# LayerNorm root by Newton steps, first scores ahead of the last normalisation, three score bank pairs, weight scaling on GpSimd

### What is the reference?

```python
h = modulate(rms_norm(x, g_norm1), sh1, sc1)           # mod = silu(c) @ w_mod + b_mod, six parts
hc = modulate(rms_norm(ctx, g_norm1), csh1, csc1)
q, k, v, a, g = jnp.split(h @ w_in, SPLITS, axis=-1)
k_c, v_c = ...                                         # the same weights, from hc
y_na = neighbourhood_attention(q, k, v, k_c, v_c, key_tok, bias)   # one softmax over window + 256 context keys
u = depthwise_conv(a * sigmoid(g), conv_w, conv_b)     # width 31
mu = mean(u); xc = u - mu; var = mean(xc * xc)         # LayerNorm over 512 channels
y_cv = silu(xc * rsqrt(var + EPS) * ln_g + ln_b)
x = x + gt1 * (concat([y_na, y_cv]) @ w_out)
h2 = modulate(rms_norm(x, g_norm2), sh2, sc2)
x = x + gt2 * ((silu(gate) * val) @ w_down)            # gate, val = split(depthwise_conv3(h2 @ w_up))
return rms_norm(x, g_final)
```

### Which lines change?

Five things change together. (1) LayerNorm's root is made by VectorE alone: an integer guess from the bits of the variance and three Newton steps of three operations each, in three schedule steps `convr`; ScalarE's `Sqrt` goes, VectorE's `reciprocal` too. (2) The guard that held `convt` back in the last group goes, and the first two `qprep` and `qk` steps stand ahead of what is left of the convolution steps; the wait of the scores for all LayerNorm work moves from head 0 to head 2. The last block has four `tm` buffers of its own, and its four `Silu` come after head 3 (`convy`). (3) The scores rotate over three bank pairs, (0,1), (2,3), (6,7), which the modulation matmuls share. (4) The transposes of a normalised query tile are made in two halves, in the free columns of the banks of `pv` (4 and 5). (5) `wscale` moves from VectorE to GpSimd. One `memset` also writes 32-bit words in place of 16-bit ones.

```diff
@@ schedule()
-            if g < len(GROUPS) or not (conv and conv[0] and conv[0][0] == "convt"):
-                out += [x for x in conv[:1] if x]
-                conv = conv[1:]
+            out += [x for x in conv[:1] if x]
+            conv = conv[1:]
...
-                    conv += [("conv", b, c) for c in range(4)] + [("convs", b), ("convr", b)] + [("convt", b, c) for c in range(4)]
+                    conv += [("conv", b, c) for c in range(4)] + [("convs", b)] + [("convr", b, i) for i in range(3)] + [("convt", b, c) for c in range(4)]
...
-    out += [x for x in conv if x]
+    out += [("qprep", 0), ("qprep", 1), ("qk", 0), ("qk", 1)] + [x for x in conv if x]
     out += [("modload", 0), ("modload", 1)]
     mods = [("mod", k) for k in range(len(MODS))] + [("modB",)]
-    out += [("qprep", 0), ("qprep", 1), ("qk", 0), ("qk", 1)]
...
+        if n == 3:
+            out += [("convy", NCB - 1, c) for c in range(4)]
...
-    return [("pv", m)] + ([("ynorm", qt, h // 4)] if h in (3, 7) else []) + ([("yfin", qt - 1)] if h == 2 and qt else [])
+    return ([("pv", m)] + ([("ynorm", qt, h // 4)] if h in (3, 7) else []) + ([("yfin", qt - 1, 1)] if h == 2 and qt else [])
+            + ([("yfin", qt, 0)] if h == 6 else []))
@@ banks
-        def qk_banks(n):
-            return ((0, 1), (2, 3))[n % 2]
+        AUSES = [step for step in ORDER if step[0] in ("qk", "mod")]
+        def att_banks(use):
+            n = AUSES.index(use)
+            pair = (0, 2, 6)[n % 3]
...
@@ TensorE, qk
-                        q.wait_ge(v_ln, LN * NCB)
...
-                    q.wait_ge(a_ex, n - 1)
+                    if emptier is not None:
+                        q.wait_ge(emptier, count)
...
+                    if n >= 2:
+                        q.wait_ge(v_ln, LN * NCB)
@@ TensorE, yfin
-                    tps = PS[6].bitcast(BF16)
-                    for c in range(4):
-                        mm = T.transpose(tps[:, c * 128:(c + 1) * 128], on[qt % 2][:, c * 128:(c + 1) * 128], ident[:])
+                    tps = PS[4 + half].bitcast(BF16)
+                    for c in range(2):
+                        mm = T.transpose(tps[:, 520 + c * 128:648 + c * 128], on[qt % 2][:, (2 * half + c) * 128:(2 * half + c + 1) * 128], ident[:])
@@ ScalarE
-                elif kind == "convs":
...
-                    A.activation(rsd[:, 0:n], rsd[:, 0:n], AF.Sqrt, bias=epsT[:, 0:1]).then_inc(a_rsd, 1)
-                elif kind == "convt":
+                elif (kind == "convt" and step[1] < NCB - 1) or kind == "convy":
...
@@ VectorE, convs and convr
+                    V.tensor_scalar(rsd[:, 0:n], rsd[:, 0:n], EPS, None, ALU.add).then_inc(v_ln, 1)
...
+                    V.tensor_scalar(tm[1].bitcast(I32)[:, 0:n], rsd.bitcast(I32)[:, 0:n], -0.5, 1597463007.0,
+                                    ALU.mult, ALU.add).then_inc(v_ln, 1)
...
-                    V.reciprocal(rsd[:, 0:n], rsd[:, 0:n]).then_inc(v_ln, 1)
...
+                    V.tensor_tensor(tm[0][:, 0:n], tm[1][:, 0:n], tm[1][:, 0:n], ALU.mult).then_inc(v_ln, 1)
...
+                    V.scalar_tensor_tensor(tm[0][:, 0:n], tm[0][:, 0:n], -0.5, rsd[:, 0:n], ALU.mult, ALU.mult).then_inc(v_ln, 1)
...
+                    V.scalar_tensor_tensor(root[:, 0:n], tm[0][:, 0:n], 1.5, tm[1][:, 0:n], ALU.add, ALU.mult).then_inc(v_ln, 1)
@@ wscale, from VectorE to GpSimd
-                    V.tensor_tensor(wout[:, kc, o:o + 256], wout[:, kc, o:o + 256], gt1b[:, o:o + 256], ALU.mult).then_inc(v_ws, 1)
+                    G.tensor_tensor(wout[:, kc, o:o + 256], wout[:, kc, o:o + 256], gt1b[:, o:o + 256], ALU.mult).then_inc(g_ws, 1)
```

More of the change, by code:

```diff
@@ L8 @@
 BF16 = mybir.dt.bfloat16
+I32 = mybir.dt.int32
 AF = mybir.ActivationFunctionType
@@ L167, in schedule @@
             out += [("load", 0)]
-    out += pv_steps(NQ * 8 - 1) + [("yfin", NQ - 1)]
+    out += pv_steps(NQ * 8 - 1) + [("yfin", NQ - 1, 1)]
     assert not mods
@@ L324, in build @@
         r = Region(U4_LO, HI)
+        tmL = [sb(r, f"tmL{i}", [128, CN], F32) for i in range(4)]
+        r = Region(U4_LO, HI)
         wmS = sb(r, "wmS", [128, 8, 2 * D], BF16)
@@ L397, in build @@
             sem("a_" + n) for n in ("c", "cr", "ssq", "q", "sg", "v", "etab")]
-        a_cvb, a_sqb, a_rsd, a_yc, a_ex, a_ssq2, a_std2, a_xn2, a_hh = [
-            sem("a_" + n) for n in ("cvb", "sqb", "rsd", "yc", "ex", "ssq2", "std2", "xn2", "hh")]
+        a_cvb, a_sqb, a_yc, a_ex, a_ssq2, a_std2, a_xn2, a_hh = [
+            sem("a_" + n) for n in ("cvb", "sqb", "yc", "ex", "ssq2", "std2", "xn2", "hh")]
         a_gl, a_vl, a_v2, a_sl, a_ssq3 = [sem("a_" + n) for n in ("gl", "vl", "v2", "sl", "ssq3")]
@@ L402, in build @@
             sem("v_" + n) for n in ("init", "mod", "A1", "A2", "gt", "xn", "hm", "h", "k", "u", "kc", "vc")]
-        v_w4, v_ln, v_ws, v_qb, v_q0, v_pb, v_rec, v_on, v_yT = [
-            sem("v_" + n) for n in ("w4", "ln", "ws", "qb", "q0", "pb", "rec", "on", "yT")]
+        v_w4, v_ln, v_m2, v_qb, v_q0, v_pb, v_rec, v_on, v_yT = [
+            sem("v_" + n) for n in ("w4", "ln", "m2", "qb", "q0", "pb", "rec", "on", "yT")]
         v_h20, v_xh, v_xm, v_rst2, v_hm2, v_h2, v_ds = [sem("v_" + n) for n in ("h20", "xh", "xm", "rst2", "hm2", "h2", "ds")]
         v_g1, v_gl, v_vl, v_dn, v_fin = [sem("v_" + n) for n in ("g1", "gl", "vl", "dn", "fin")]
-        g_ms, g_rst, g_qb, g_va, g_hid, g_ms3, g_rst3 = [
-            sem("g_" + n) for n in ("ms", "rst", "qb", "va", "hid", "ms3", "rst3")]
+        g_ms, g_rst, g_ws, g_qb, g_va, g_hid, g_ms3, g_rst3 = [
+            sem("g_" + n) for n in ("ms", "rst", "ws", "qb", "va", "hid", "ms3", "rst3")]
         ORDER = schedule()
@@ L439, in build, with tm_of @@
         CBANK = (4, 5, 6, 7)
-        LN = 12
+        def tm_of(b, c):
+            return tmL[c] if b == NCB - 1 else tm[c % 2]
+        LN = 22
         def tm_done(b, c):
-            return LN * b + 4 + 2 * c + 2
+            return LN * b + 14 + 2 * c + 2
         def h_buf(g):
@@ L450, in last_read_h @@
             return p_v, NTH[("v", GROUPS[g][0] + GROUPS[g][1] - 1)]
-        def qk_banks(n):
-            return ((0, 1), (2, 3))[n % 2]
+        AUSES = [step for step in ORDER if step[0] in ("qk", "mod")]
+        def att_banks(use):
+            n = AUSES.index(use)
+            pair = (0, 2, 6)[n % 3]
+            if n < 3:
+                return pair, None, 0
+            kind, k = AUSES[n - 3]
+            if kind == "qk":
+                return pair, a_ex, k + 1
+            return (pair, v_gt, k + 1) if k < NGATE else (pair, v_m2, k - NGATE + 1)
         def down_banks(t):
@@ L498, in pe @@
                     q.wait_ge(d_wm[k % 2], 16 * (k // 2 + 1))
+                    b0, emptier, count = att_banks(step)
+                    if emptier is not None:
+                        q.wait_ge(emptier, count)
                     if k < NGATE:
                         q.wait_ge(a_cr, 1)
-                        q.wait_ge(v_gt, k)
                         for kc in range(8):
-                            mm = T.matmul(PS[7][:, 0:256], crep[:, kc, :], w[:, kc, :], start=(kc == 0), stop=(kc == 7))
+                            mm = T.matmul(PS[b0][:, 0:256], crep[:, kc, :], w[:, kc, :], start=(kc == 0), stop=(kc == 7))
                         mm.then_inc(p_row, 1)
                     else:
-                        q.wait_ge(v_gt, NGATE)
                         for sub in range(2):
-                            col = 2 * ((k - NGATE) * 2 + sub)
                             for kc in range(8):
-                                mm = T.matmul(PS[7][:, col:col + 2], w[:, kc, sub * 128:(sub + 1) * 128], ccb[:, kc, :],
+                                mm = T.matmul(PS[b0][:, 2 * sub:2 * sub + 2], w[:, kc, sub * 128:(sub + 1) * 128], ccb[:, kc, :],
                                               start=(kc == 0), stop=(kc == 7))
@@ L580, in pe @@
                     kts, nl, _ = keys_of(qt)
-                    hc, b0 = h // 2, qk_banks(n)[0]
+                    hc = h // 2
+                    b0, emptier, count = att_banks(step)
                     if n == 0:
-                        q.wait_ge(v_ln, LN * NCB)
                         q.wait_ge(v_vc, 2)
@@ L604, in pe @@
                     q.wait_ge(v_on, 2 * qt - 1 + h // 4)
+                    q.wait_ge(v_yT, 2 * qt - 1 + h // 4)
                     for j in range(nl + 2):
@@ L609, in pe @@
                 elif kind == "yfin":
-                    qt = step[1]
-                    q.wait_ge(v_on, 2 * qt + 2)
-                    q.wait_ge(v_yT, qt)
-                    tps = PS[6].bitcast(BF16)
-                    for c in range(4):
-                        mm = T.transpose(tps[:, c * 128:(c + 1) * 128], on[qt % 2][:, c * 128:(c + 1) * 128], ident[:])
+                    qt, half = step[1:]
+                    q.wait_ge(v_on, 2 * qt + half + 1)
+                    tps = PS[4 + half].bitcast(BF16)
+                    for c in range(2):
```

(66 more changed lines are left out.)

### Where does the old version spend its time?

How to read it: one execution, slowest core, us unless ns; L and a number is a source line. 1 busy time by engine, 2 the same in 40 slices (tenths; PEclk the granted TensorE clock), 3 DMA queues, 4 the chain that set the end, 5 groups by cost and what they waited for, 6 DMA issues and landing times.

```text
span 1037.6 us, 19876 instructions; the slowest of 8 cores (1025.3 to 1037.6 us)
## 1 busy us (share of the span) xinstructions
PE 872.6 (84%) x6746; PEld 496.6 (48%) x6820; DVE 686.6 (66%) x1042; ACT 552.9 (53%) x876; POOL 357.0 (34%) x399
## 2 busy tenths in 40 slices
PE   0279999887646688687997999999999999999993
PEld 0234444344325577674554555555555555555541
DVE  4345465463436589563797887876866866876786
ACT  1022443435357688684756555555555555555663
POOL 3012023020211111200002665664655655654673
PEclk9999999999977899989998999999999999999996
DMA  9996144240562955912430507006007007000223
GB/s 170 170 203 155 51 111 95 57 111 2 123 126 35 133 68 77 131 26 82 142 102 21 92 2 122 1 11 112 1 1 122 1 1 122 2 1 1 82 82 162
DMA packets 57027, 80.74 MB, mean 78 GB/s; under 512 B 4449, under 2 KB 41569, under 8 KB 56930
## 3 DMA queue, kind: packets, MB, share of 16 engines
q0 software_dynamic: 40512, 41.75, 26.5%
q1 hardware_dynamic: 16418, 37.73, 12.0%
HBM read 99.38 MB, written 8.39 MB: 104 GB/s over the span
## 4 chain that ended last, share of the span: by engine, by line
PE 62%; DVE 11%; DMA 9%; ACT 8%; issue 7%; POOL 1%; another core or an unknown queue 0%; DVEq 0%; ACTq 0%; POOLq 0%; SPq 0%
PE psbig L668 13%; PE psbig L675 13%; PE psbig L689 13%; PE psbig L481 11%; DMA sb_wm<-w_mod 4%; DMA sb_wmS<-w_mod 3%; PE psbig L636 3%; ACT sb_pT L757 3%; PE psbig L564 3%; PE psbig L596 2%; DVE sb_xm L1014 1%; DVE sb_pT L941 1%; DMA sb_bst<-btab 1%; DVE sb_gl L1002 1%; ACT sb_gl L792 1%
## 5 line engine op out<-in xcount | busy, mean ns | idle before, releaser
L1090 POOL TENSOR_TENSOR sb_vl<-sb_vl,sb_v 128x410 f32<-128x410 f32 (+1 forms) x110 | 120.8, 1098 | 283.6 <-DVE sb_vl L1008 283.6
L668 PE MATMUL psbig<-sb_h2T,sb_wupg 128*128 128x412 bf16 (+1 forms) x880 | 172.3, 339 | 1.1 <-DVE sb_gl L1005 1.1
L689 PE MATMUL psbig<-sb_wdn,sb_hid 128*128 128x512 bf16 x663 | 161.2, 384 | 12.3 <-POOL sb_hid L1097 9.1
L675 PE MATMUL psbig<-sb_h2T,sb_wupv 128*128 128x412 bf16 (+1 forms) x880 | 171.1, 337 | 0.0
L481 PE MATMUL psbig<-sb_hT,sb_win 128*128 128x512 bf16 (+3 forms) x655 | 135.0, 360 | 25.2 <-ACT sb_sg L724 4.8
L1097 POOL TENSOR_TENSOR sb_hid<-sb_sl,sb_vl 128x410 bf16<-128x410 f32 (+1 forms) x110 | 133.0, 1209 | 23.1 <-POOL sb_vl L1090 22.8
L757 ACT ACTIVATE sb_pT<-psbig 128x896 bf16<-128x896 f32 (+1 forms) x136 | 117.3, 903 | 36.2 <-PE psbig L596 33.6
L792 ACT ACTIVATE sb_gl<-psbig,sb_fcb,sb_fcw 128x410 f32<-128x410 f32 (+1 forms) x110 | 75.8, 689 | 102.8 <-PE psbig L668 102.8
L668 PEld LDWEIGHTS psbig<-sb_h2T,sb_wupg 128*128 128x128 bf16 x880 | 86.2, 98 | 75.6 <-issue 3.3
L1014 DVE TENSOR_TENSOR sb_xm<-psbig,sb_xm 128x1024 f32<-128x1024 f32 x96 | 116.0, 1216 | 6.8 <-PE psbig L689 6.8
L675 PEld LDWEIGHTS psbig<-sb_h2T,sb_wupv 128*128 128x128 bf16 x880 | 86.0, 98 | 67.3 <-issue 0.2
(11 more groups left out here) (128 smaller groups left out, 1191.3 us busy)
## 6 DMA issues: line engine op xcount, KB each, us to landing
sb_xt<-x SPq DMA_DIRECT2D x19, 512.0 KB, 4.9
sb_wm<-w_mod POOLq DMA_DIRECT2D x16, 512.0 KB, 7.8
sb_xr<-x SPq DMA_DIRECT2D x16, 512.0 KB, 3.7
out<-sb_xm SPq DMA_DIRECT2D x16, 512.0 KB, 2.6
sb_wupg<-w_up POOLq DMA_DIRECT2D x4, 1024.0 KB, 11.4
sb_wupv<-w_up POOLq DMA_DIRECT2D x4, 1024.0 KB, 15.5
sb_wdn<-w_down POOLq DMA_DIRECT2D x4, 1024.0 KB, 19.6
sb_bst<-btab SPq DMA_DIRECT2D x8, 448.0 KB, 8.1
```

The source lines that it names most:

```text
L668: mm = T.matmul(PS[bg][:, 0:no + 2], wupg[s][:, kc, i * 128:(i + 1) * 128], h2T[:, kc, o0:o0 + no + 2], start=(kc == 0), stop=(kc == 7))
L675: mm = T.matmul(PS[bg + 1][:, 0:no + 2], wupv[s][:, kc, i * 128:(i + 1) * 128], h2T[:, kc, o0:o0 + no + 2], start=(kc == 0), stop=(kc == 7))
L689: mm = T.matmul(PS[b0 + half][:, :], hid[:, i, t * 128:(t + 1) * 128], wdn[s][:, i, half * 512:(half + 1) * 512], start=(i == 0), stop=(i ...
L1090: G.tensor_tensor(vl[k][:, 0:no], vl[k][:, 0:no], v2[k][:, 0:no], ALU.add).then_inc(g_va, 1)
```

### How fast was the old version?

| | |
|---|---|
| the profiled execution's own time | 1038.63 us |
| its span, slowest core (cores 1025.3 to 1037.6) | 1037.6 us |
| busy: TensorE / VectorE / ScalarE / GpSimd | 872.6 / 686.6 / 552.9 / 357.0 us |
| front stage | 0 to 317.6 us |
| attention stage, 136 heads | 317.6 to about 477 us |
| exponential of one head, 128x896 (L757), mean | 903 ns |
| multiplication of one head with the bias table (L941), mean of a piece | 447 ns |
| GpSimd product of 128x410 elements, bf16 out (L1097), mean | 1209 ns |

### What did the forecast say?

Between heads it took ScalarE as the floor, about 0.9 us a head, with VectorE busy 30.67 of 34 us from 384 to 418 us. Gains of 4 + 1 + 6.5 - 1.5 = 10 us gave 1028 us, between 1015 and 1038.

### What happened to the run time?

Change in run time: +0.62%.

The changed kernel took 1046.12 us (median of 5 runs, lowest 1042.55; the kernel before, on the same chips, 1038.77). The ratio to the kernel before is 1.0062, with a 95% interval of 1.0034 to 1.0089: slower, by 0.62% or 6.4 us, where 1028 us was forecast. Two of the five runs, 1166.84 and 1171.95 us, were slow ones, with the granted clock of one die at 0.80 to 0.82 where it is 0.96 otherwise, and the ratio is taken from the other three (1042.55, 1044.16 and 1046.12 us). The profiled execution has a span of 1045.1 us on its slowest core (cores 1033.5 to 1045.1).

A forecast was written before the change was run, and what follows sets the result against it.

The forecast's parts named there:

- The step that failed: Attention heads 28 to 83: scaling moved to GpSimd and a third bank pair cut 1.08 to 0.98 us each, 5.5 us off.
- nothing comes off there: From 418 to 446 us, and near 340 us, heads wait for modulation weights: no gain.
- 4 us off: Front stage's last group: block 3's matmuls fill TensorE's gaps and its LayerNorm moves behind longer projections, 4 us gained.
- 1.5 us back: Four earlier blocks: VectorE's added 4 us in each makes TensorE wait for banks, 1.5 us lost.
- I take 1 us off: TensorE's 21.2 us idle before the heads: earlier table exponentials, against head 2's 7 us and Silu's 5.5 us; 1 us gained.
- The way to the other side: Added VectorE chains hold the projection banks, 3 us a block; head 2 and Silu outweigh the tables' gain: 1043 us.

### Why was the prediction wrong?

**The main cause.** The change lost 6 us, and not the 10 us gain that was forecast, because it moved the 32 products that scale w_out from VectorE to GpSimd. There GpSimd's products held up VectorE's multiplication of the exponentials with the bias table. With this move undone and all else as changed, the kernel took 1031.4 us (ratio to before 0.9939, where before took 1037.7); with this move alone made, the kernel before took 1053.6 us (1.0156). In the changed kernel 36 of the 136 heads took 52.1 us where they had taken 38.3, and a multiplication of 0.49 us took up to 5.18 us:

- VectorE's multiplication reads two operands from SBUF and waits while GpSimd reads SBUF. All 110 multiplications that overlapped a product by over 0.1 us took longer than usual (at least 626 ns). With the scaling back on VectorE and memsets, which only write, in its place on GpSimd, none did (longest 494 ns, 99 overlapped a memset).
- It can wait for a whole run of GpSimd instructions: up to eight passed inside one multiplication. Of the 110, 83 waited for only one or two and cost 3.6 us a core; 26 waited for four to eight and cost 11.0 us. What decides between the two stays open. With the products held back by a wait per head the longest multiplication fell to 2.32 us and the kernel took 1036.7 us.
- TensorE has nothing to do in such a wait, and behind it its granted clock was lower. It stood idle for 5.19 us beside the multiplication of 5.18 us; then the granted clock was 0.50 of full speed (1.2 GHz) from 396.4 to 398.0 us, and a head's five score matmuls took 0.72 us where they had taken 0.44 at 1.00 (2.4 GHz). In 371 to 417 us the mean granted clock was 0.78 on core 0, where it had been 1.00 before. How much of the loss is this clock's was not separated.

**The step that failed.** The forecast took 5.5 us off the 56 heads 28 to 83, from 1.08 to 0.98 us each, because VectorE gives 13.4 us of scaling to GpSimd and a third bank pair is there. It put no price on the products once they were on GpSimd. GpSimd did have idle time (6.85 of 34 us busy from 384 to 418 us). Idle time of an engine says nothing on what its instructions do to a neighbour's. VectorE was rid of 13.4 us, but its multiplications grew by 15.2 us a core in heads 48 to 84, in lumps. The third bank pair gave nothing that can be seen: heads 27 to 48, where no scaling runs, took 29.0 us before and 29.0 us with all changes but the move; heads 111 to 135 took 21.6 and 21.5 us. (It came together with the halved transposes, and was not tried without them.) The 56 heads took 66.5 us before, 81.9 in the changed kernel and 66.8 with the move undone: in place of a gain of 5.5 us this term was a loss of 15.4 us, of which all but 0.3 us came with the move. What VectorE's relief would be worth without the contention no run shows.

**The heads that wait for modulation weights, "nothing comes off there".** Right. Heads 84 to 111 took 36.6 us before, 35.9 in the changed kernel and 36.0 with the move undone, though they began 7.9 us later than before in the one and 6.8 us earlier in the other.

**The last projection group, "4 us off", and "1.5 us back" for the added VectorE work.** The forecast had the matmuls of a convolution block fill the gaps of the last projections, and the longer LayerNorm chains of VectorE cost TensorE some waits. The two together, a gain of 2.5 us, were near: the last projection matmul ended at 292.9 us before and at 289.3 in the changed kernel (median over the cores), 3.6 us earlier. The added VectorE chains did not hold TensorE: in 100 to 230 us, on the slowest cores, TensorE was busy 127.2 of 130 us where it had been 123.0, with 8.9 us more of VectorE work, and the other cores show the same (126.0 to 127.2, for 121.3 to 124.4). How the 3.6 us divide between the two terms was not tried.

**"I take 1 us off" between the projections and the heads.** Right in kind, wrong in size: it gave 4.4 us. From the last projection matmul to head 6 it took 28.6 us before and 24.2 in the changed kernel. Head 2 did wait for LayerNorm, 8.91 us where 7 were forecast, and the four Silu with their tables took 5.2 us, for 5.5. What was mis-sized is how much sooner all of it begins. The first exponential of the bias tables came at 276.3 us instead of 287.9 and the last ended at 290.1 instead of 307.6, so that heads 0 and 1 began at 294.5 instead of 315.8. Part of this is order: the exponentials no longer queue behind the last block's convolution and its square root. And part is the tables' own loads, to which the forecast gave no term: on the slowest core the eight loads took a median of 8.1 us from issue to landing before and 5.0 in the changed kernel, and ScalarE waited 9.8 us for them before and 5.3 after. Which share is Newton's, the order's or the loads' was not tried.

**The way to the other side.** The forecast did name a time near the measured one, 1043 us, but by another way: VectorE's added chains holding the projection banks. That way did not occur: head 6 began 8.0 us earlier than before. That the time came near is luck.

### What carries over to other kernels?

Before moving an elementwise operation to an idle GpSimd, list what VectorE does at the same time and where its operands lie. In this case a VectorE instruction that reads two operands from SBUF was held by a GpSimd instruction that reads SBUF (5.18 us for 0.49), and a copy between SBUF tiles was held even by memsets on GpSimd (3.32 us for 0.29); here the scaling of w_out was 13 to 16 us cheaper on the busy VectorE than on the idle GpSimd. Look at the slowest instruction of a line beside its mean: the mean rose by a quarter and the median by 4 ns, while the slowest rose tenfold.

### What did the runs show of the hardware that was not expected?

- A VectorE product that meets a run of GpSimd products can wait for the run and not for one instruction: 5.18 us for a product of 0.49 us, with seven GpSimd products and a memset in between. It got in after one or two of them in 83 of 110 cases.
- VectorE instructions that read one operand from PSUM kept their time beside GpSimd's products: in the changed kernel 27 normalisations of half a query tile, 128x256 from PSUM, overlapped one and took 425 ns at most, and the copies of the transposes out of PSUM that did took 0.28 us.
- The memset of `qT` written as 64x256 words of 32 bits took 0.27 us where 64x512 words of 16 bits had taken 0.48 us.
